# Hybrid encoder block on eight cores: the first norm's tiles are turned by DMA transposes instead of by TensorE

## The chip, the cores and the metric

The kernel runs on eight cores of one Trainium2 chip. Each core computes one of the eight sequences of the batch (4096 positions of width 1024) from beginning to end with no exchange between cores. The metric is the device time of the slowest core in microseconds (us), as the median of several executions.

Each core has TensorE (PE: matmuls, and transposes by a matmul with the identity), VectorE (DVE), ScalarE (ACT), GpSimd (POOL) and SyncE (SP). SP computes nothing: it issues DMAs, one after the other, and waits on semaphores between them. The 16 DMA engines of a core serve SP's queue and POOL's queue (which converts fp32 to bf16 on the way). Each engine is one in-order stream of instructions, and all ordering between engines is by semaphores written out by hand.

## The reference

For each sequence one layer is computed (shortened):

```
h = rmsnorm(x, norm1_g)               # x * rsqrt(mean(x^2) + eps) * g
q, k, v, u, g_attn, g_ssm = split(h @ w_in)
attn = windowed_gqa(rope(q), rope(k), v, sink)     # |i-j| <= 128
ssm  = bidirectional_s5(u, ...)
merged = sigmoid(g_attn) * (attn @ w_ab) + sigmoid(g_ssm) * (ssm @ w_sb)
x = x + merged @ w_out
x = x + swiglu(rmsnorm(x, norm2_g))
y = rmsnorm(x, norm_f_g)
```

Only the first line, and the way its result reaches the product with `w_in`, is touched by the change.

## The kernel before

The kernel runs five stages one after the other: projection, attention (with the tables of the state space layer), scan and gates, merge, feed-forward. The change lies in the projection, the first 215 us.

The projection goes over 32 tiles of 128 positions (`NT = 32`), in four blocks of eight tiles. A tile of x, 128 positions by 1024 channels in fp32 (512 KB), is loaded by SP into one of four buffers `xs4` (L1634). ACT squares and sums it (L317) and takes the root (L319); the squares themselves go into the bf16 buffer `xn` and are thrown away. DVE inverts the root (L323) and multiplies the tile by it into `xn` (L325), of which there are two, used in turn. The matmuls need the channels on the partitions, so PE turns `xn` with eight 128x128 transposes into a PSUM bank (L332), and DVE moves the result from PSUM to SBUF and multiplies it by the norm's weight (L337), which at this point is one number per partition and block of channels. The result is a 1024-channel by 128-position slice of `hTb`, a buffer that holds a block of eight tiles, twice.

From there PE makes q, k and v of a tile with 16 matmuls (L405 and L407, function `qkv`). DVE applies the rotary products (`rope`, L1050 to L1055), ACT copies the rest (L799, L801), and PE turns q and k (L418, L419, `qk_tr`), which DVE (L1066) and ACT (L805) copy out. The third product, `u`, is made for a whole block of tiles at a time (L433), spread over the tiles of the next block: none in block 0, then two pieces in the second and third tile of a block and one in each of the next four; the last and the first tile of a block instead have the transposes of u (L446) with their copies (L816 on ACT, L1077 on DVE). DVE also computes parts of the state space tables in tiles 10 to 24.

The order on each engine is written by hand and runs ahead by fixed distances. In the round of tile i, PE does the transposes of x tile i+1, then `qkv(i)`, then `qk_tr(i-1)`, then its pieces of u. ACT does the norm of tile i+3, then its part of `rope(i)`, the copy of k of tile i-1, and its copies of u. DVE does L337 for tile i+1, the norm of tile i+3 (L323, L325), `rope(i)`, the copy of q of tile i-1, and its copies of u. SP loads x tile by tile, each as soon as DVE has read the tile four before; after every eighth tile it stores the finished block of `hTb`, 2 MB, to HBM (`hTs`, L1647), where the gates stage reads it later. Early on SP also loads constants, and at tile 9 three tables (L1664). POOL loads `w_in` in two parts at the start (L1501).

Of the kernel before, what the change touches and what calls it, by code (L numbers as in the profile page):

```python
# [37 lines left out]
def build():  # L38
# [14 lines left out]
    gf_d = dram_in("gfb", [128, D])  # L53
    cst_d = dram_in("cst", [128, NCST])
# [15 lines left out]
    with st:  # L70
# [68 lines left out]
        xnA = [xn0, view(RA + 5120, [1024])]  # L139
        hTb = [view(R1, [8, 1024]), view(R1 + 16384, [8, 1024])]  # L140
# [128 lines left out]
        bc_in, ca_in, pre_done = sem("bc_in"), sem("ca_in"), sem("pre_done")  # L269
# [29 lines left out]
        sqn_done, rmn_done, rsn_done, xnn_done, nh_set = sem("sqn_done"), sem("rmn_done"), sem("rsn_done"), sem("xnn_done"), sem("nh_set")  # L299
# [6 lines left out]
        def xn_buf(t):  # L306
            return xnA[t % 2]
# [4 lines left out]
        def norm_act(t):  # L312
            xn = xn_buf(t)
            A.wait_ge(x_in[t % 4], 16 * (t // 4 + 1))
            if t >= 2:
                A.wait_ge(xtr_done, t - 1)
            A.activation(out=xn, in_=xs4[t % 4], func=AF.Square, accum_out=ssb[:, t:t + 1]).then_inc(sq_done, 1)  # L317
            A.wait_ge(sq_done, t + 1)
            A.activation(out=rsb[:, t:t + 1], in_=ssb[:, t:t + 1], func=AF.Sqrt, scale=1.0 / D, bias=EPS).then_inc(rms_done, 1)  # L319

        def norm_dve(t):
# [3 lines left out]
            DV.tensor_scalar(out=xn_buf(t), in0=xs4[t % 4], scalar1=rstd[:, t:t + 1], scalar2=None,  # L325
                             op0=ALU.mult).then_inc(xn_done, 1)

        def norm_pe(t, b):
            xn, pb = xn_buf(t), bankb(b)
            PE.wait_ge(xn_done, t + 1)  # L330
            for k in range(8):
                ins = PE.transpose(pb[:, k * 128:(k + 1) * 128], xn[:, k * 128:(k + 1) * 128], ident_b)  # L332
            ins.then_inc(xtr_done, 1)

        def norm_evac(t, b, dst, g):
            DV.wait_ge(xtr_done, t + 1)
            DV.tensor_tensor(out=dst, in0=bankb(b).rearrange("p (k c) -> p k c", k=8),  # L337
                             in1=g.unsqueeze(2).to_broadcast([128, 8, 128]), op=ALU.mult).then_inc(hT_done, 1)
# [45 lines left out]
        def pe_proj():  # L384
            def tr(i):
                if 2 <= i < 8:
                    PE.wait_ge(hT_done, i - 1)
                elif i >= 8:
                    PE.wait_ge(hT_done, i)
                norm_pe(i, tr_bank(i))  # L390

            def qkv(i):
                blk, s8 = i // 8, i % 8
                pq, pkv = bank(1 + 2 * (i % 2)), bank(2 + 2 * (i % 2))
                PE.wait_ge(hT_done, i + 1)
# [3 lines left out]
                for k in range(8):  # L399
                    if i == 0 and k == 4:  # L400
                        tr(1)
# [48 lines left out]
            tr(0)  # L450
            for i in range(NT):
                if 1 <= i < NT - 1:
                    tr(i + 1)
# [11 lines left out]
        def pe_attn():  # L465
# [78 lines left out]
            PE.wait_ge(cb2_in, 16)  # L544
# [250 lines left out]
        def act_proj():  # L795
# [24 lines left out]
            def pre_dt():  # L820
                A.wait_ge(c2_in, 16)
# [219 lines left out]
        def dve_proj():  # L1041
# [15 lines left out]
            def evac(i):  # L1057
                blk, s8 = i // 8, i % 8
                if blk >= 2:
                    DV.wait_ge(u_done, 8 * (blk - 1))  # L1060
                    DV.wait_ge(hT_out[blk % 2], 16)
                norm_evac(i, tr_bank(i), hTb[blk % 2][:, :, s8 * 128:(s8 + 1) * 128], gT[0])

# [94 lines left out]
            def coefs():  # L1158
                DV.wait_ge(ca_in, 16)
# [704 lines left out]
```

## Time and profile before

| What | us |
|---|---|
| Median of 3 runs | 1899.78 (1898.56 to 1901.45) |
| The profiled execution, its own time | 1896.12 |
| Its span (slowest core, core 7) | 1895.1 |
| Spans of the eight cores | 1888.1 to 1895.1 |
| TensorE busy | 1806.3 (95%) |
| VectorE busy | 861.1 (45%) |
| ScalarE busy | 674.3 (36%) |
| GpSimd busy | 450.0 (24%) |
| Projection, until attention's first matmul | 215.2 |

The profile is that of one execution on its slowest core. All times inside it count from the first instruction. "PEld" is the load of a matmul's stationary operand, which runs beside the matmuls. A matmul's end in the record is modelled and overlaps the next one's start, so the distance between starts is the better price. A row in the list of DMAs shows when SP or POOL issued a transfer; "to landing" is the time from there until its semaphore moved.

### The profile page before, as it was taken

To read this page: it belongs to the slowest core of one execution; us is meant where nothing else is said; L and a number is where in the kernel's file an instruction comes from. 1 tells how busy PE (TensorE), PEld (TensorE's weight loads), DVE (VectorE), ACT (ScalarE), POOL (GpSimd) and SP (SyncE) were. 2 spreads that over 40 slices of the span, in tenths; PEclk is the share of its full clock that TensorE was granted. 3 is DMA by queue.
4 is the path that set the end of the run, shared out by engine and by line. 5 is a ranking of instruction groups with operands and counts; after the bars stand their busy time and mean duration, and the time that the engine had idled before them with its cause. 6 is when DMAs were issued, how large, how long until landed. Compare 5 with 4: busy or idle time off the path is not lost.

```text
span 1895.1 us, 31221 instructions; the slowest of 8 cores (1888.1 to 1895.1 us)
## 1 busy us (share of the span) xinstructions
PE 1806.3 (95%) x10344; PEld 915.4 (48%) x10344; DVE 861.1 (45%) x1443; ACT 674.3 (36%) x1252; POOL 450.0 (24%) x465
## 2 busy tenths in 40 slices
PE   5999798799999989999999999999999999999998
PEld 3666455455555544444444444444444444444443
DVE  4887588646666616565723232322322223232222
ACT  3644498777787760001012121211212112121111
POOL 2000588636446514242520000000000000000000
PEclk9999899899999999999999999999999999999999
DMA  9533433675445468999696210202102021120201
GB/s 238 185 99 98 93 107 116 159 182 166 154 144 171 134 151 270 263 247 271 208 194 118 78 56 34 89 12 79 56 34 90 12 100 34 45 89 12 78 1 56
DMA packets 99085, 223.78 MB, mean 118 GB/s; under 512 B 22392, under 2 KB 57780, under 8 KB 92212
## 3 DMA queue, kind: packets, MB, share of 16 engines
q1 hardware_dynamic: 61012, 153.07, 24.9%
q0 software_dynamic: 24768, 28.88, 10.6%
q10 hardware_dynamic: 13152, 39.85, 5.5%
q8 instruction: 89, 1.46, 0.3%
q14 instruction: 64, 0.52, 0.1%
HBM read 174.07 MB, written 76.01 MB: 132 GB/s over the span
## 4 chain that ended last, share of the span: by engine, by line
PE 83%; DVE 4%; issue 4%; DMA 3%; ACT 3%; POOL 2%; SPq 1%; DVEq 0%; ACTq 0%; POOLq 0%
PE psum L783 16%; PE psum L764 16%; PE psum L769 16%; PE psum L593 10%; PE psum L704 6%; PE psum L718 6%; PE psum L433 2%; PE psum L473 2%; PE psum L690 2%; PE psum L610 1%; PE psum L476 1%; PE psum L405 1%; DMA tabs<-arena 1%; PE psum L494 1%; PE psum L747 1%
## 5 line engine op out<-in xcount | busy, mean ns | idle before, releaser
L764 PE MATMUL psum<-arena 128*128 128x512 bf16 x1408 | 332.6, 379 | 1.4 <-DVE arena L1430 1.3
L769 PE MATMUL psum<-arena 128*128 128x512 bf16 x1408 | 332.6, 379 | 0.0
L1466 DVE TENSOR_TENSOR arena<-psum,arena 128x512 bf16<-128x512 f32 x176 | 121.6, 691 | 425.3 <-PE psum L769 415.7
L783 PE MATMUL psum<-arena 128*128 128x512 bf16 x1408 | 305.2, 379 | 0.0
L1023 ACT ACTIVATE arena<-psum 128x512 f32<-128x512 f32 x176 | 104.8, 596 | 450.3 <-PE psum L764 448.6
L593 PE MATMUL psum<-arena 128*128 128x512 bf16 x1024 | 231.9, 379 | 9.9 <-ACT arena L933 9.7
L783 PEld LDWEIGHTS psum<-arena 128*128 128x128 bf16 x1408 | 137.8, 98 | 166.1
L769 PEld LDWEIGHTS psum<-arena 128*128 128x128 bf16 x1408 | 137.8, 98 | 166.1
L1583 POOL TENSOR_SCALAR arena<-arena 128x1 f32<-128x1 f32 x64 | 12.2, 190 | 863.6 <-ACT arena L1031 537.3
L764 PEld LDWEIGHTS psum<-arena 128*128 128x128 bf16 x1408 | 136.4, 98 | 161.4 <-issue 2.4
L593 PEld LDWEIGHTS psum<-arena 128*128 128x128 bf16 x1024 | 99.1, 98 | 118.9 <-issue 12.5
L1031 ACT ACTIVATE arena<-arena 128x1024 bf16<-128x1024 f32 x32 | 33.8, 1057 | 291.7 <-DVE arena L1478 291.7
L1478 DVE TENSOR_TENSOR arena<-psum,arena 128x512 f32<-128x512 f32 x64 | 44.3, 691 | 169.3 <-PE psum L783 169.3
L1601 POOL TENSOR_TENSOR arena<-arena 128x512 bf16<-128x512 f32 x64 | 82.6, 1292 | 151.6 <-DVE arena L1415 151.4
L704 PE MATMUL psum<-arena 128*128 128x512 bf16 x512 | 112.5, 379 | 1.8 <-DVE arena L1405 1.8
L718 PE MATMUL psum<-arena 128*128 128x512 bf16 x512 | 112.0, 379 | 1.7 <-POOL arena L1601 1.7
L874 ACT ACTIVATE arena<-psum 128x512 bf16<-128x512 f32 x188 | 100.1, 637 | 18.4 <-PE psum L476 18.4
L1255 DVE TENSOR_TENSOR arena<-arena 128x512 bf16<-128x512 f32 (+1 forms) x80 | 88.9, 1111 | 18.9 <-DMA tabs<-arena 9.6
L405 PE MATMUL psum<-arena 128*128 128x512 bf16 x256 | 89.2, 393 | 8.5 <-DMA arena<-w_in 7.6
L1415 DVE TENSOR_TENSOR arena<-psum,arena 128x512 f32<-128x512 f32 x128 | 87.4, 690 | 21.1 <-PE psum L704 20.1
L933 ACT ACTIVATE arena<-psum 128x512 f32<-128x512 f32 x128 | 75.9, 594 | 36.8 <-PE psum L593 29.7
L1529 POOL TENSOR_TENSOR arena<-arena 128x512 f32<-128x512 f32 x64 | 87.2, 1371 | 1.9 <-DVE arena L1255 1.9
(149 smaller groups left out, 2262.0 us busy)
## 6 DMA issues: line engine op xcount, KB each, us to landing
arena<-x SPq DMA_DIRECT2D x64, 512.0 KB, 6.9
arena<-x2s SPq DMA_DIRECT2D x64, 512.0 KB, 4.4
tabs<-arena SPq DMA_DIRECT2D x16, 1024.0 KB, 3.9
arena<-tabs SPq DMA_DIRECT2D x32, 512.0 KB
sgs<-arena ACTq DMA_DIRECT2D x16, 1024.0 KB, 6.9
arena<-sgs SPq DMA_DIRECT2D x16, 1024.0 KB, 10.7
x2s<-arena ACTq DMA_DIRECT2D x32, 512.0 KB, 8.4
y<-arena SPq DMA_DIRECT2D x32, 512.0 KB, 2.6
```

The costliest lines, as they stand in the source:

```text
L405: PE.matmul(pq, lhsT=lhs, rhs=wA[:, k, 0:512].rearrange("p (a j d) -> p j a d", a=2, j=4), start=k == 0, stop=k == 7)
L593: ins = PE.matmul(gate_bank(q), lhsT=wgc[m // 4][:, k, (m % 4) * 128:(m % 4 + 1) * 128], rhs=hTg[n % 2][:, k, :], start=k == 0, stop=k == 7)
L704: ins = PE.matmul(bank((6, 7, 0, 1)[q % 4]), lhsT=wbr[:, ki, mo * 128:(mo + 1) * 128], rhs=src[:, ki, cs], start=ki == 0, stop=ki == 3)
L718: ins = PE.matmul(bank(4 + half), lhsT=mgT[:, k, sub * 128:(sub + 1) * 128], rhs=wout[:, k, half * 512:(half + 1) * 512], start=k == 0, st ...
L764: ins = PE.matmul(bank(mo % 2), lhsT=wfg[mo // 4][:, k, ms], rhs=hh[:, k, :], start=k == 0, stop=k == 7)
L769: ins = PE.matmul(bank(2 + mo % 2), lhsT=wfu[mo // 4][:, k, ms], rhs=hh[:, k, :], start=k == 0, stop=k == 7)
L783: ins = PE.matmul(bank(4 + half), lhsT=aT[:, mo, sub * 128:(sub + 1) * 128], rhs=wfd[mo // 4][:, mo % 4, half * 512:(half + 1) * 512], sta ...
L874: A.activation(out=Pt[it % 2][d + 1], in_=bank(q % 3), func=AF.Exp, scale=0.125).then_inc(P_done, 1)
L1023: A.activation(out=sgf[mo % 2], in_=bank(mo % 2), func=AF.Silu).then_inc(sgf_done, 1)
L1255: return DV.tensor_tensor(out=out, in0=in0, in1=in1, op=op)
L1415: DV.tensor_tensor(out=t12[q % 4], in0=bank((6, 7, 0, 1)[q % 4]), in1=sgi[n % 2][br][:, mo, :], op=ALU.mult).then_inc(t12_done, 1)
L1466: DV.tensor_tensor(out=aT[:, mo, :], in0=bank(2 + mo % 2), in1=sgf[mo % 2], op=ALU.mult).then_inc(aT_done, 1)
```

## The change

The PE transposes, their PSUM banks and DVE's L337 are taken out. In their place SP issues one DMA transpose per tile, from `xn` (128 positions by 1024 channels, bf16, 256 KB) straight into the tile's slice of `hTb`. Since the weight can no longer be one number per partition, it is multiplied in ahead of the transpose: it is loaded as a new 512 KB fp32 tensor `g1b` (the weight repeated on all partitions), and DVE's `TENSOR_SCALAR` becomes a `SCALAR_TENSOR_TENSOR` with two fp32 operands in SBUF. `g1b` takes the place of the fourth x buffer. ACT's squares now wait until the transpose of the tile two before has landed (it reads the `xn` buffer they write), and PE's `qkv` waits for the landing too. In the third and fourth block the wait that a slice of `hTb` is free moves from DVE to SP. POOL's second part of `w_in` is released by the third x tile instead of the fourth.

```
@@ norm_act / norm_dve
-            A.wait_ge(x_in[t % 4], 16 * (t // 4 + 1))
+            A.wait_ge(x_in[t % 3], 16 * (t // 3 + 1))
             if t >= 2:
-                A.wait_ge(xtr_done, t - 1)
+                A.wait_ge(xT_in[t % 2], 16 * (t // 2))
...
-            DV.tensor_scalar(out=xn_buf(t), in0=xs4[t % 4], scalar1=rstd[:, t:t + 1], scalar2=None,
-                             op0=ALU.mult).then_inc(xn_done, 1)
-        def norm_pe(t, b):
-            xn, pb = xn_buf(t), bankb(b)
-            PE.wait_ge(xn_done, t + 1)
-            for k in range(8):
-                ins = PE.transpose(pb[:, k * 128:(k + 1) * 128], xn[:, k * 128:(k + 1) * 128], ident_b)
-            ins.then_inc(xtr_done, 1)
-        def norm_evac(t, b, dst, g):
-            DV.wait_ge(xtr_done, t + 1)
-            DV.tensor_tensor(out=dst, in0=bankb(b).rearrange("p (k c) -> p k c", k=8),
-                             in1=g.unsqueeze(2).to_broadcast([128, 8, 128]), op=ALU.mult).then_inc(hT_done, 1)
+            DV.scalar_tensor_tensor(out=xn_buf(t), in0=xs4[t % 3], scalar=rstd[:, t:t + 1], in1=g1b,
+                                    op0=ALU.mult, op1=ALU.mult).then_inc(xn_done, 1)
@@ pe_proj
-                PE.wait_ge(hT_done, i + 1)
+                PE.wait_ge(xT_in[i % 2], 16 * (i // 2 + 1))
...
-                if 1 <= i < NT - 1:
-                    tr(i + 1)
                 qkv(i)
@@ dve_proj
+            DV.wait_ge(c_in, 32)
             norm_dve(0)
-            DV.wait_ge(c_in, 16)
-            evac(0)
...
-                if i + 1 < NT:
-                    evac(i + 1)
@@ pool_program
-                    PL.wait_ge(x_in[3], 16)
+                    PL.wait_ge(x_in[2], 16)
@@ sp_program
+                if t >= 3:
+                    SP.wait_ge(xn_done, t - 2)
+                SP.dma_start(out=xs4[t % 3], in_=x_d[t * 128:(t + 1) * 128, :]).then_inc(x_in[t % 3], 16)
+            def turn_x(t):
+                blk, s8 = t // 8, t % 8
+                SP.wait_ge(xn_done, t + 1)
+                if blk >= 2 and s8 == 0:
+                    SP.wait_ge(u_done, 8 * (blk - 1))
+                    SP.wait_ge(hT_out[blk % 2], 16)
+                SP.dma_start_transpose(out=hTb[blk % 2][:, :, s8 * 128:(s8 + 1) * 128], in_=xn_buf(t)).then_inc(xT_in[t % 2], 16)
...
+            for t in range(1, NT):
+                if t + 2 < NT:
+                    load_x(t + 2)
+                turn_x(t)
+                if t == 7:
                     for dst, src in ((B1t, B1_d), (B2t, B2_d), (CN, CT2_d)):
...
+                if t >= 10 and t % 8 == 2:
+                    spill_h((t - 10) // 8)
```

SP's queue at the start of the kernel, before. `x`, `cst` and `cstb` are the tile and the constants; `wA_in0` says that the first half of the first part of `w_in` is there.

```order
L1634 DMA arena<-x 128x1024 [waits barrier_Pool_Activation_PE_DVE_SP_release]
L1654 DMA arena<-cstb 128x128
L1655 DMA arena<-cst 128x104
L1634 DMA arena<-x 128x1024
L1634 DMA arena<-x 128x1024 [waits wA_in0]
L1634 DMA arena<-x 128x1024
L1657 DMA arena<-cst 128x1315
L1658 DMA arena<-cstb 128x1152
L1634 DMA arena<-x 128x1024 [waits xn_done] x6
```

The same queue of the changed kernel:

```order
0 L1599 DMA arena<-x 128x1024 [waits barrier_Pool_Activation_PE_DVE_SP_release]
1 L1624 DMA arena<-g1b 128x1024
2 L1625 DMA arena<-cst 128x104
3 L1626 DMA arena<-cstb 128x128
4 L1599 DMA arena<-x 128x1024
5 L1607 DMA_TRANSPOSE arena<-arena 128x8x128 [waits xn_done]
6 L1599 DMA arena<-x 128x1024 [waits wA_in0]
7 L1631 DMA arena<-cst 128x1315
8 L1632 DMA arena<-cstb 128x1152
9 L1599 DMA arena<-x 128x1024 [waits xn_done]
10 L1607 DMA_TRANSPOSE arena<-arena 128x8x128 [waits xn_done]
11 L1599 DMA arena<-x 128x1024 [waits xn_done]
```

`g1b` now stands ahead of the small constants and the second tile, and the transpose of tile 1 (row 10) stands behind two x tiles and both large constants.

One round of VectorE in block 0, before: its work for the next tile (L337), the norm of the tile three ahead, `rope`, and the copy of q.

```order
30 L337 TENSOR_TENSOR arena<-psum,arena 128x8x128 [waits xtr_done]
31 L323 RECIPROCAL arena<-arena 128x1 [waits rms_done]
32 L325 TENSOR_SCALAR arena<-arena 128x1024 [waits rstd_done]
33 L1050 TENSOR_TENSOR arena<-psum,arena 128x160 [waits qkv_done,qktr_done]
34 L1051 TENSOR_TENSOR arena<-psum,arena 128x160
35 L1054 TENSOR_TENSOR arena<-arena 128x10x8 [waits rope_prod]
36 L1055 TENSOR_TENSOR arena<-arena 128x10x8
37 L1066 COPY arena<-psum 128x512 [waits qktr_done]
```

The same round of the changed kernel:

```order
26 L322 RECIPROCAL arena<-arena 128x1 [waits rms_done]
27 L324 SCALAR_TENSOR_TENSOR arena<-arena 128x1024 [waits rstd_done]
28 L1025 TENSOR_TENSOR arena<-psum,arena 128x160 [waits qkv_done,qktr_done]
29 L1026 TENSOR_TENSOR arena<-psum,arena 128x160
30 L1029 TENSOR_TENSOR arena<-arena 128x10x8 [waits rope_prod]
31 L1030 TENSOR_TENSOR arena<-arena 128x10x8
32 L1034 COPY arena<-psum 128x512 [waits qktr_done]
```

The instruction behind `xtr_done` is gone, and the multiplication between ACT's root and `rope` is the two-operand one. On TensorE the eight transposes ahead of each `qkv` are gone and nothing else moves.

## Rows read from the trace of the kernel before

**Rows 1.** Busy time of each engine in four stretches, of the projection
```profile
core 7: us, PE busy (x) PEld busy (x) DVE busy (x) ACT busy (x) POOL busy (x), PEclk, DMA share, GB/s
0.00:24.70 24.70, 7.91 (x40) 4.28 (x40) 5.18 (x9) 6.69 (x13) 7.08 (x18) 1.00 0.91 199
24.70:58.20 33.50, 28.82 (x232) 17.94 (x233) 25.53 (x63) 17.79 (x47) 3.10 (x6) 1.00 0.99 287
58.20:188.00 129.80, 122.62 (x890) 81.88 (x888) 101.34 (x227) 69.70 (x156) 1.79 (x2) 0.97 0.38 110
188.00:215.20 27.20, 22.97 (x155) 15.07 (x154) 9.99 (x23) 8.13 (x15) 7.01 (x2) 0.94 0.83 167
```

**Rows 2.** Groups by line, projection: busy us, mean ns | idle before, releasers
```profile
L337 DVE TENSOR_TENSOR arena<-psum,arena 128x1024 bf16<-128x1024 bf16 x32 | 39.0, 1217 | 4.3 <-PE psum L332 2.9 <-DVE arena L1099 0.5 <-DVE arena L1120 0.3
L325 DVE TENSOR_SCALAR arena<-arena 128x1024 bf16<-128x1024 f32 x32 | 24.1, 753 | 3.8 <-DVE arena L323 0.5
L332 PE MATMUL psum<-arena 128*128 128x128 bf16 x256 | 21.1, 229 | 14.8 <-DVE arena L325 8.7 <-DVE arena L337 6.0
```

**Rows 3.** Waits, who for whom, 56 to 200 us: total, times, longest
```profile
PE psum L332 <- DVE arena L337: 5.1, 6, 2.3
```

**Rows 4.** TensorE in order of time around tile 19: start, duration
```profile
124.78 0.61 PE L332 MATMUL psum<-arena 128*128 128x128 bf16 x8 [0.73 <-DVE arena L337]
125.22 0.38 PE L405 MATMUL psum<-arena 128*128 128x512 bf16 x1
...
127.82 0.39 PE L418 MATMUL psum<-arena 128*128 128x128 bf16 x4
128.05 0.22 PE L419 MATMUL psum<-arena 128*128 128x128 bf16 x1
128.10 1.90 PE L433 MATMUL psum<-arena 128*128 128x512 bf16 x8
129.84 0.61 PE L332 MATMUL psum<-arena 128*128 128x128 bf16 x8
```

**Rows 5.** ACT and DVE in order of time, one round of block 0
```profile
48.32 1.06 ACT L317 ACTIVATE arena<-arena 128x1024 bf16<-128x1024 f32 x1
...
49.87 0.16 DVE L323 RECIPROCAL arena<-arena 128x1 f32<-128x1 f32 x1 [0.67 <-ACT arena L319]
50.14 0.75 DVE L325 TENSOR_SCALAR arena<-arena 128x1024 bf16<-128x1024 f32 x1
50.81 0.32 DVE L1050 TENSOR_TENSOR arena<-psum,arena 128x160 f32<-128x160 f32 x1
...
51.45 0.56 ACT L799 CAST arena<-psum 128x480 bf16<-128x480 f32 x1 [1.68 <-DVE arena L1051]
...
52.28 0.27 ACT L805 COPY arena<-psum 128x128 bf16<-128x128 bf16 x1
52.44 1.06 ACT L317 ACTIVATE arena<-arena 128x1024 bf16<-128x1024 f32 x1
```

**Rows 6.** DVE groups by line and shape, from 1300 us on
```profile
L1482 DVE SCALAR_TENSOR_TENSOR arena<-arena 128x1024 f32<-128x1024 f32 x22 | 28.3, 1285 | 53.8 <-POOL arena L1586 53.8
```

**Rows 7.** TensorE in order of time: `qkv` of tiles 0, 1, 9 and 31 begins
```profile
14.69 0.59 PE L405 MATMUL psum<-arena 128*128 128x512 bf16 x1 [6.17 <-DMA arena<-w_in]
...
24.77 0.38 PE L405 MATMUL psum<-arena 128*128 128x512 bf16 x1 [0.53 <-DVE arena L337]
...
58.23 0.38 PE L405 MATMUL psum<-arena 128*128 128x512 bf16 x1
...
188.00 0.38 PE L405 MATMUL psum<-arena 128*128 128x512 bf16 x1
```

**Rows 8.** DMA queues, 0 to 24 us: packets, MB, share of 16 engines
```profile
q0 software_dynamic: 1152, 1.57, 48.5%
q1 hardware_dynamic: 1107, 3.09, 41.7%
```

**Rows 9.** The same, 24 to 50 us, and 50 to 90 us
```profile
q1 hardware_dynamic: 1772, 6.09, 69.9%
...
q1 hardware_dynamic: 1256, 6.19, 52.4%
```

**Rows 10.** The same, 215 to 340 us (tables and small stores)
```profile
DMA packets 12578, 11.53 MB, mean 92 GB/s; under 512 B 10840, under 2 KB 11275, under 8 KB 11275
...
q1 hardware_dynamic: 12555, 11.25, 27.1%
```

**Rows 11.** SP's issues in order of time, 14 to 25 us
```profile
14.62 0.80 SPq L1634 DMA_DIRECT2D arena<-x  x2
15.47 0.64 SPq L1657 DMA_DIRECT2D arena<-cst  x1
16.15 0.43 SPq L1658 DMA_DIRECT2D arena<-cstb  x1
```

**Rows 12.** Landing: constants (issues view), x tiles (source view of L1634)
```profile
arena<-cst SPq DMA_DIRECT2D x1, 657.5 KB, 9.4
arena<-cstb SPq DMA_DIRECT2D x1, 288.0 KB, 9.4
...
DMA to landing us min/median/max: 3.3/4.9/11.6
```

More of the change, by code:

```diff
@@ L53, in build @@
     gf_d = dram_in("gfb", [128, D])
+    g1_d = dram_in("g1b", [128, D])
     cst_d = dram_in("cst", [128, NCST])
@@ L139, in build @@
         xnA = [xn0, view(RA + 5120, [1024])]
+        g1b = xs4[3]
         hTb = [view(R1, [8, 1024]), view(R1 + 16384, [8, 1024])]
@@ L313, in norm_act @@
             xn = xn_buf(t)
[L314 removed]
+            A.wait_ge(x_in[t % 3], 16 * (t // 3 + 1))
             if t >= 2:
[L316 to L317 removed]
+                A.wait_ge(xT_in[t % 2], 16 * (t // 2))
+            A.activation(out=xn, in_=xs4[t % 3], func=AF.Square, accum_out=ssb[:, t:t + 1]).then_inc(sq_done, 1)
             A.wait_ge(sq_done, t + 1)
@@ L1502, in pool_program @@
                                  in_=win_d[kc * 128:(kc + 1) * 128, c0:c0 + w]).then_inc(wu_in if c0 else wA_in[kc // 4], 16)
-            PL.wait_ge(xtr_done, NT)
+            for k in range(2):
+                PL.wait_ge(xT_in[k], 16 * 16)
             for c in range(2):
@@ L1645, in spill_h @@
             def spill_h(blk):
-                SP.wait_ge(hT_done, 8 * (blk + 1))
+                for k in range(2):
+                    SP.wait_ge(xT_in[k], 64 * (blk + 1))
                 SP.dma_start(out=hT_d[blk], in_=hTb[blk % 2]).then_inc(hT_out[blk % 2], 16)
-            for t in range(NT):
-                if t == 2:
-                    SP.wait_ge(wA_in[0], 64)
-                load_x(t)
-                if t == 0:
-                    SP.dma_start(out=cstb[:, 0:128], in_=cstb_d[:, 0:128]).then_inc(cb_in, 16)
-                    SP.dma_start(out=cst[:, 0:NC0], in_=cst_d[:, 0:NC0]).then_inc(c_in, 16)
-                if t == 3:
-                    SP.dma_start(out=cst[:, NC0:NCST], in_=cst_d[:, NC0:NCST]).then_inc(c2_in, 16)
-                    SP.dma_start(out=cstb[:, 128:NCSTB], in_=cstb_d[:, 128:NCSTB]).then_inc(cb2_in, 16)
-                if t == 28:
+            load_x(0)
+            SP.dma_start(out=g1b, in_=g1_d).then_inc(c_in, 16)
+            SP.dma_start(out=cst[:, 0:NC0], in_=cst_d[:, 0:NC0]).then_inc(c_in, 16)
+            SP.dma_start(out=cstb[:, 0:128], in_=cstb_d[:, 0:128]).then_inc(cb_in, 16)
+            load_x(1)
+            turn_x(0)
+            SP.wait_ge(wA_in[0], 64)
+            load_x(2)
+            SP.dma_start(out=cst[:, NC0:NCST], in_=cst_d[:, NC0:NCST]).then_inc(c2_in, 16)
+            SP.dma_start(out=cstb[:, 128:NCSTB], in_=cstb_d[:, 128:NCSTB]).then_inc(c2_in, 16)
+            for t in range(1, NT):
+                if t + 2 < NT:
+                    load_x(t + 2)
+                turn_x(t)
+                if t == 26:
                     SP.wait_ge(pre_done, 1)
-                    SP.dma_start(out=sgf1, in_=CT1_d).then_inc(ca_in, 16)
-                if t == 9:
+                    SP.dma_start(out=sgf1, in_=CT1_d).then_inc(bc_in, 16)
+                if t == 7:
                     for dst, src in ((B1t, B1_d), (B2t, B2_d), (CN, CT2_d)):
                         SP.dma_start(out=dst.rearrange("p a b -> p (a b)"), in_=src).then_inc(bc_in, 16)
-                if t >= 12 and t % 8 == 4:
-                    spill_h((t - 12) // 8)
+                if t >= 10 and t % 8 == 2:
+                    spill_h((t - 10) // 8)
             spill_h(3)
@@ L1850 @@
         "w_out": f(w_out)[0], "w_fg": f(w_ffn_gate)[0], "w_fu": f(w_ffn_up)[0], "w_fd": f(w_ffn_down)[0],
+        "g1b": np.ascontiguousarray(np.broadcast_to(f(norm1_g).reshape(1, D), (128, D))),
         "gfb": np.ascontiguousarray(np.broadcast_to(f(norm_f_g).reshape(1, D), (128, D))),
```

43 lines of the change are left out of this document (11 added, 32 removed).

## The prediction

> **What bounds the kernel now.** I looked first at the stretches of the projection, the only stage that the change touches. From tile 9 on TensorE is busy 122.6 of 129.8 us while the DMA engines stand at 0.38; in block 0 (24.7 to 58.2 us) TensorE has gaps and the DMA engines stand at 0.99 [rows 1]. So two things must be asked: what paces block 0, and whether anything follows TensorE closely afterwards. The order of time answers the first. One round of ACT and DVE in block 0 is a closed loop: ACT's squares (48.32), DVE's reciprocal (49.87), its multiplication (50.14), `rope` (50.81), ACT's copies (51.45 to 52.28), the next squares (52.44), 4.12 us [rows 5]. DVE's L337 lies beside ACT's squares and is not in this loop. The tiles follow at (58.23 - 24.77) / 8 = 4.18 us [rows 7]. For the second: a TensorE round with one piece of u takes 129.84 - 124.78 = 5.06 us, of which the transposes are 125.22 - 124.78 = 0.44 [rows 4]. The loop of ACT and DVE with a copy of u on ACT (about 0.6) would be 4.7, right behind it.
>
> After the projection attention starts with TensorE without a gap and the later stages are unchanged, so what the projection gains or loses goes to the end.
>
> **What is removed.** 32 times eight transposes at 0.44 us are 14.1 us of TensorE, and 39.0 us of L337 on DVE; TensorE waited 5.1 us in all for L337 after 56 us [rows 2 to 4]. Were TensorE the only limit, that would be up to 19 us gained.
>
> **What is added on DVE.** The multiplication had one SBUF tile as input and took 0.75 us [rows 2]. The feed-forward's final norm has the new form, two fp32 tiles of 1024 in SBUF: 1.285 us [rows 6]. Its output is fp32 and here bf16; I take it as it is, +0.53 us. It lies in the loop: 4.12 becomes 4.65. Lower bound: it stays at 0.75, as if the second operand were free.
>
> **The price of a transpose.** No row shows one. I call T the time that its 256 KB (0.262 MB) hold SP's ring. Below: they move like x tiles. From 50 to 90 us SP's queue took 52.4% of 40 us = 21.0 us for 6.19 MB, 295 KB/us [rows 9]: T = 0.9, an x tile (0.524 MB) 1.8, a store of a block (2.1 MB) 7.1. Otherwise they move in rows of a 128x128 block, 256 B each, so 1024 pieces; that is an assumption. The stretch with mostly small packets had 12,555 packets in 27.1% of 125 us times 16 engines = 542 us, 43 ns each [rows 10]: 1024 x 43 ns / 16 = 2.8 us. Above: the converting loads of `w_in`, 1152 packets in 48.5% of 24 x 16 us = 162 ns each [rows 8]: 10.3 us. I take 2.8, since that row is the one with pieces under 512 B, and keep 0.9 and 10.3 for the range. Landing adds what is fixed: an x tile alone lands in 3.3 us [rows 12], minus 1.8 = 1.5.
>
> The Trainium skill (Advanced Engine Details and Errata, X-Bar Transpose (TRN2)) says such DMAs are as fast as ordinary ones; by that T would be the lower bound. Its page VectorE: DVE Perf Modes (The three transpose paths) gives 1309 ns for one 128x128 block by DMA against 390 ns on TensorE; eight in a row would be an estimate of 10.5 us by that page, and the time that of the long case below. The sum uses neither.
>
> **The start.** `g1b` is 0.524 MB ahead of what follows in a full set of DMA engines. SP's queue took 10.0 us of engine time for 3.09 MB there [rows 8]: +1.7 us on the arrival of `w_in`, so on tile 0 (14.69, rows 7) and on everything SP issues after it. Now tile 1: its transpose stands behind x 2, both large constants and x 3. These same transfers were issued from 14.62 to 16.15 and the last landed 9.4 us later, at 25.5 [rows 11, 12]. Moved by 1.7 that is 27.3, plus T: `qkv(1)` at 30.1 instead of 24.8. **+5.3** (with T = 0.9: +3.4).
>
> **Block 0.** While `w_in` still loads, SP's queue moves 6.09 MB in 26 us [rows 9], an x tile per 2.2 us; with T a tile costs the ring 5.0. Four tiles at 5.0 instead of 4.18: **+3.4**. The next four run at the loop's 4.65: **+1.9**. The three tables (1.31 MB, 4.4 us of the ring) stand before the transpose of tile 8; part is covered by the lead of the transposes: **+2** (0 to 4.4). So tile 9 starts 12.6 us later.
>
> **Tiles 9 to 31.** Per eight tiles TensorE's rounds and the loops compare as follows. Before, two tiles with two pieces of u 6.80, four with one 5.06, two with none are set by the loop with its copy, 5.12: 44.1 us. After: 6.36 twice; with one piece the loop is later than TensorE's 4.62, 5.25 where ACT copies u, 4.65 where DVE does; 5.65 twice: 43.8. The transposes' 0.44 us are given back to the lengthened loop. **-0.8** for 22 tiles. Of the 5.1 us of waits for L337 I count half, since the loop is next: **-2.5**. The ring must carry 1.8 + T + 7.1/8 = 5.5 us per tile against 129.8/22 = 5.9 available: it fits, but each of three block stores stands 7.1 us long ahead of a load and a transpose on which ACT's squares of two tiles later wait, and `rope` behind them: **+4** (0 to 10). At tiles 16 and 24 the transpose may be issued only when the last piece of u of the older block is done; from there TensorE has `qkv` 2.60, `qk_tr` 0.28 and two times 0.44 ahead, 3.8 us, against a landing of 1.5 + 2.8 = 4.3, and ACT's squares queue behind it: **+2.4** for both.
>
> **Sum.** 5.3 + 3.4 + 1.9 + 2 - 0.8 - 2.5 + 4 + 2.4 = +15.7 us. The profiled execution took 1896.1, which gives 1911.8; the median of the runs stands 3.7 above that execution, so the forecast for the median is 1899.8 + 15.7 = 1915.
>
> **Rivals.**
> *Short transposes.* T = 0.9: start +3.4, block 0 +3.8 (eight tiles at 4.65), afterwards -0.8 - 2.5: +3.9, 1904. For it: the ring is 38% busy after block 0. It stays a little slower than before, because the loop is longer.
> *Faster, by a cheap multiplication.* If the new operation takes 0.75 us like the old and T = 0.9, the loop stays at 4.12. Then block 0 costs nothing more, the rounds after it are 12.7 + 9.4 + 9.2 + 10.2 = 41.6 against 44.1 per eight tiles, -6.8 for 22, and all 5.1 us of the waits go: 3.4 - 6.8 - 5.1 = -8.5, 1891. It decides below about 1.12 us per multiplication, where the two short cases cross zero. Against it: 1.285 us at 22 instances [rows 6].
> *Long transposes.* The ring becomes the bound above T = 5.9 - 1.8 - 0.9 = 3.2, and each further us costs 31. With T = 5 that is +56 on top of the forecast, about 1970. With T = 10.3: 31 tiles at 12.1 plus 21 for stores and 4 for tables are 400 us from 27.3, then the 27.2 after tile 31 [rows 1]: the projection would end at 456 instead of 215, 2140.
> *The waits are hidden anyway.* The unloading of DVE helps only in tiles 10 to 24, where it also computes tables; more than the 5.1 us of recorded waits cannot come from there.
>
> **Chances and range.** Forecast case (T from 1.8 to 3.5, +9 to +28): 0.42. Short: 0.27, of which 0.17 falls within 0.2% of before (3.8 us, about what a measurement of this kernel can tell) and 0.10 above. Faster: 0.12. Long: 0.19. That is faster 0.12, same 0.17, slower 0.71. For the range I leave out the lower part of the faster case (0.08) and T above 5 (0.12): 1895 to 1968.
>
> **What would show it.** Right: `qkv(1)` near 30, `qkv(9)` near 71; the new multiplication at 1.25 to 1.3 us; rounds of ACT and DVE in block 0 at 4.65 or more; `qkv` waiting for the DMA in block 0 and behind the stores; attention starting near 231. Wrong: a transpose that lands in 2 to 3 us, a multiplication under 1.1, or ACT's squares and `qkv` waiting for a transpose in every tile, with the DMA share near 1 after block 0, which would mean the long case.

## The result: 1913.7 us, 0.7% slower, and the profile after

| | before | changed |
|---|---|---|
| Median (11 runs each) | 1900.50 | 1913.73 |
| Ratio | | 1.0073, 95% interval 1.0058 to 1.0089 |
| Profiled execution, own time | 1896.12 | 1910.71 |
| Attention's first matmul | 215.2 | 228.1 |

Nearly the whole difference lies in the projection: attention starts 12.9 us later, and all that stands behind it takes 1681.6 us instead of 1679.9. (In two of the eleven runs of each kernel the cores of one die show a lower clock and the time is above 2170 us; the medians of the table include them, the ratios leave them out, and the medians without them are 1899.78 and 1912.56.)

Part 3 of the page and the source view of the transpose (duration of an issue, then the landing) give the price that no row of before could:

```profile
q1 hardware_dynamic: 94948, 161.99, 27.3%
...
L1607 SPq DMA_TRANSPOSE arena<-arena x32: 1232/1241/4897, 10.5 to 192.1; - x32
...
  PE psum L383: 29.5, 4
  ACT arena L316: 16.3, 6
...
DMA to landing us min/median/max: 3.0/3.7/13.2
```

SP's queue was busy 27.3% of 1909.7 us = 521.4 us instead of 24.9% of 1895.1 = 471.9. Less 1.7 for `g1b`, a transpose held the engines (521.4 - 471.9 - 1.7) / 32 = 1.5 us. The packets are 33,936 more; 32 x 1024 would be 32,768. The bytes are 8.92 MB more, 0.52 of them `g1b`'s, and the rest over 32,768 packets is 256 B each. So the transposes do move in 1024 pieces of 256 B, as assumed, but at 23 ns each and not 43. This is a mean over crowded and empty stretches: around the transpose issued at 181.8 us, with nothing beside it, 1056 packets took 68.4% of 2 x 16 us, 21 ns each. One lands in 3.0 us when nothing is beside it, and in up to 13.2.

The multiplication, by line, in the projection (compare [rows 2] and [rows 6]), and the loop of ACT and DVE in order of time ([rows 5]):

```profile
L324 DVE SCALAR_TENSOR_TENSOR arena<-arena 128x1024 bf16<-128x1024 f32 x32 | 41.1, 1284 | 3.3
```

```profile
47.38 1.06 ACT L316 ACTIVATE arena<-arena 128x1024 bf16<-128x1024 f32 x1
48.93 0.16 DVE L322 RECIPROCAL arena<-arena 128x1 f32<-128x1 f32 x1 [1.80 <-ACT arena L318]
49.20 1.28 DVE L324 SCALAR_TENSOR_TENSOR arena<-arena 128x1024 bf16<-128x1024 f32 x1
50.40 0.32 DVE L1025 TENSOR_TENSOR arena<-psum,arena 128x160 f32<-128x160 f32 x1
...
51.03 0.56 ACT L774 CAST arena<-psum 128x480 bf16<-128x480 f32 x1 [2.21 <-DVE arena L1026]
...
51.87 0.27 ACT L780 COPY arena<-psum 128x128 bf16<-128x128 bf16 x1
52.03 1.06 ACT L316 ACTIVATE arena<-arena 128x1024 bf16<-128x1024 f32 x1
```

From squares to squares it is 52.03 - 47.38 = 4.65 us, where it was 4.12. DVE now waits 1.8 us for ACT in each round instead of 0.67: it has been relieved of L337, and that relief is idle time, since the loop passes through its longer multiplication.

TensorE's waits over the projection, as groups by line: for the transposed tile, and for ACT's copy of k ahead of `qk_tr` (the latter was 6.2 us before):

```profile
L383 PE MATMUL psum<-arena 128*128 128x512 bf16 x256 | 92.4, 403 | 29.5 <-DMA arena<-arena 29.5
...
L396 PE MATMUL psum<-arena 128*128 128x128 bf16 x128 | 12.5, 221 | 22.8 <-ACT arena L780 22.8
```

29.5 us in four waits, 21.0 of it before the very first matmul. After block 0 TensorE never waits for a transpose; it waits for the loop instead. The stretches ([rows 1]) say the same:

```profile
core 6: us, PE busy (x) PEld busy (x) DVE busy (x) ACT busy (x) POOL busy (x), PEclk, DMA share, GB/s
0.00:30.40 30.40, 4.70 (x16) 2.10 (x16) 4.34 (x6) 5.34 (x10) 9.82 (x23) 0.97 0.99 203
30.40:72.80 42.40, 28.87 (x168) 15.66 (x168) 20.82 (x55) 18.40 (x48) 0.00 (x0) 0.90 0.90 212
72.80:201.30 128.50, 115.00 (x721) 72.32 (x719) 87.32 (x205) 70.38 (x159) 1.79 (x2) 0.96 0.73 187
201.30:228.10 26.80, 22.57 (x155) 14.96 (x153) 10.57 (x23) 8.12 (x15) 7.01 (x2) 0.94 0.70 113
```

The stretches are cut at the same tiles as before (1, 9, 31). The middle one is 128.5 us long, 1.3 us shorter than before, with 7.6 us less work on TensorE in it.

The start of `qkv` of some tiles and of attention, in us, read from TensorE's order of time in this kernel and all that follow, makes the comparisons below short:

| kernel | tile 0 | 1 | 2 | 5 | 9 | 31 | attention | tiles 9 to 31 |
|---|---|---|---|---|---|---|---|---|
| before | 14.7 | 24.8 | 28.1 | 41.3 | 58.2 | 188.0 | 215.2 | 129.8 |
| changed | 21.0 | 30.5 | 38.4 | 52.6 | 72.9 | 201.3 | 228.1 | 128.5 |
| e1_mult_only | 16.0 | 26.1 | 32.5 | 46.8 | 65.5 | 197.5 | 225.6 | 131.9 |
| e2_plain_mult | 22.1 | 31.3 | 39.3 | 52.0 | 70.9 | 192.3 | 220.7 | 121.3 |
| e3_dma_from_10 | 14.4 | 24.7 | 30.9 | 43.6 | 60.8 | 186.7 | 214.9 | 125.9 |
| e4_twice | 22.5 | 41.6 | 47.3 | 61.9 | 84.8 | 214.5 | 242.6 | 129.7 |
| e5_dma_from_2 | 14.6 | 30.4 | 36.2 | 50.7 | 71.8 | 202.7 | 230.9 | 130.9 |
| e6_dma_from_10_plain | 14.3 | 24.1 | 29.1 | 41.7 | 58.2 | 180.0 | 208.4 | 121.8 |
| e7_no_g1b | 20.4 | 30.2 | 38.4 | 51.1 | 69.5 | 190.5 | 217.5 | 121.1 |
| e8_weight_pool | 14.7 | 24.8 | 28.1 | 41.3 | 57.8 | 196.2 | 224.5 | 138.4 |
| e9_weight_dve | 14.3 | 24.6 | 30.4 | 41.5 | 58.0 | 185.6 | 212.4 | 127.6 |
| e10_weight_dve_bf16 | 14.6 | 25.0 | 29.8 | 42.0 | 58.5 | 183.8 | 212.5 | 125.4 |
| e11_turn0_first | 19.5 | 35.0 | 39.9 | 54.0 | 72.6 | 200.6 | 229.5 | 128.0 |
| e12_w_later | 22.0 | 29.1 | 33.9 | 52.7 | 71.9 | 200.6 | 227.6 | 128.7 |

Each row is one core, the slowest of one execution, and the eight cores of an execution differ: `qkv(1)` starts at 23.7 to 25.3 before and at 27.7 to 30.5 in the changed kernel, tile 9 at 57.0 to 58.8 and at 70.1 to 74.3. Up to tile 9 the programs of e8 and e9 are the same, and yet tile 2 starts at 28.1 in one and at 30.4 in the other, where TensorE ran `qkv(1)` at the lower of its two clock levels. Differences of 1 or 2 us between two rows are therefore not to be trusted. As the median of the eight cores attention starts at 213.9 before, 226.2 in the changed kernel, 224.9 in e1, 219.6 in e2, 208.4 in e6, 214.1 in e9 and 211.5 in e10.

### The profile page after: what moved, and what is told of

The parts are those of the page before. It is cut to its first block, busy times and chain, and to the rows that moved or that the text cites. A ratio compares the mean times of both kernels' runs of the same rounds, so it can differ in the third digit from the quotient of the medians.

```text
span 1909.7 us, 30626 instructions; the slowest of 8 cores (1901.1 to 1909.7 us)
## 1 busy us (share of the span) xinstructions
PE 1796.1 (94%) x10088; PEld 901.8 (47%) x10088; DVE 842.5 (44%) x1411; ACT 674.9 (35%) x1252; POOL 450.1 (24%) x465
## 3 DMA queue, kind: packets, MB, share of 16 engines
q1 hardware_dynamic: 94948, 161.99, 27.3%
q0 software_dynamic: 24768, 28.88, 10.5%
## 4 chain that ended last, share of the span: by engine, by line
PE 80%; DMA 5%; DVE 4%; issue 4%; ACT 3%; POOL 2%; SPq 1%; DVEq 0%; ACTq 0%; POOLq 0%
PE psum L758 16%; PE psum L739 15%; PE psum L744 15%; PE psum L568 10%; PE psum L693 6%; PE psum L679 6%; PE psum L411 2%; DMA arena<-arena 2%; PE psum L448 2%; PE psum L665 2%; PE psum L585 1%; DMA arena<-kps 1%; PE psum L451 1%; ACT arena L316 1%; PE psum L469 1%
## 5 line engine op out<-in xcount | busy, mean ns | idle before, releaser
L1549 POOL TENSOR_SCALAR arena<-arena 128x1 f32<-128x1 f32 x64 | 12.2, 190 | 864.3 <-ACT arena L1006 536.8
L383 PE MATMUL psum<-arena 128*128 128x512 bf16 x256 | 92.4, 403 | 29.5 <-DMA arena<-arena 29.5
L908 ACT ACTIVATE arena<-psum 128x512 f32<-128x512 f32 x128 | 75.8, 593 | 37.3 <-PE psum L568 29.8
```

Source lines behind the costliest of these rows:

```text
L383: PE.matmul(pq, lhsT=lhs, rhs=wA[:, k, 0:512].rearrange("p (a j d) -> p j a d", a=2, j=4), start=k == 0, stop=k == 7)
```

## The experiments

Ten of the twelve kernels are cut from one text: the changed kernel, with the old functions put back and a choice for each tile. `BY_DMA` is the set of tiles turned by DMA, `FUSED` the set with the new multiplication, `NB` the number of x buffers, `G_LOAD` whether `g1b` is loaded at the start, `G_AT` the tile after which it is loaded instead. With all 32 tiles in both sets it is the changed kernel, with both empty and `NB = 4` the kernel before. Each diff below is against the settings of the changed kernel. e11 and e12 are the changed kernel with one edit.

### Which part costs: the multiplication or the transpose

```
-BY_DMA = set(range(32))
+BY_DMA = set()
```

> All tiles turned by TensorE and copied out by a plain DVE copy, as before, but with the new multiplication (g1b loaded first, three x buffers). Theory A (terms of the sum): the start moves by at most 1.7 us for g1b, block 0 runs at the longer loop of 4.65 us per tile (+3.8 us to tile 9), and afterwards the rounds with one piece of u fall behind the loop (+1.4 us per eight tiles, +3.9): about +9 us against before, roughly two thirds of what the whole change costs. Rival B (the loss is the waiting for transposes by DMA): at most +2 us.

Measured: 1.0053 of before (1.0032 to 1.0074), +10 us. Tile 9 starts 7.3 us late and the stretch behind it is 2.1 us longer. Without a single DMA transpose, the kernel has lost three quarters of what the change costs. Rival B falls. But the multiplication is not all of it. Here are ACT's squares of tile 3, before and in e1:

```profile
22.80 1.06 ACT L317 ACTIVATE arena<-arena 128x1024 bf16<-128x1024 f32 x1 [0.43 <-DMA arena<-x]
27.24 1.06 ACT L344 ACTIVATE arena<-arena 128x1024 bf16<-128x1024 f32 x1 [3.53 <-DMA arena<-x]
```

In the changed queue x tile 3 stands behind both large constants (rows 6 to 9 of the list above), and the step from tile 1 to tile 2 is 6.4 us here instead of 3.3. Together with 1.3 us at tile 0, some 4 of the 7.3 us come from `g1b` and the new order of the loads. From tile 2 to tile 9 the longer multiplication costs 2.9 us, and with the 2.1 behind it about 5 in all.

```
-FUSED = set(range(32))
+FUSED = set()
```

> The changed kernel with the old one-operand multiplication; the norm's weight is left out of the computation, g1b is still loaded. Theory A: the loop of ACT and DVE is back at 4.12 us, so block 0 gets about 3 us shorter and tiles 9 to 31 about 6 us: 8 to 9 us below the changed kernel, about 1905. Rival B (waits for the transposes' landing set the pace): within 2 us of the changed kernel.

Measured: 1.0017 of before (0.9999 to 1.0035), +3.2 us, and so about 10.6 us below the changed kernel; 8 to 9 was expected. The trace puts 2.0 us of it before tile 9 and 7.2 between tiles 9 and 31; up to attention 1.6 are lost again, which leaves 7.4. Rival B falls here too: with transposes landing just as late (3.0 least, 3.7 median, 13.2 at most) the time follows the multiplication.

```
-BY_DMA = set(range(32)); FUSED = set(range(32)); G_AT = 0
+BY_DMA = set(range(10, 32)); FUSED = BY_DMA; G_AT = 3
```

> Tiles 0 to 9 are turned by TensorE with the old multiplication, tiles 10 to 31 by DMA with the new one; g1b is loaded after tile 3. Theory A: the start and block 0 are as before, and from tile 10 on the DMA way costs nothing or gains the 1.5 us that the changed kernel's trace shows between tile 9 and attention: before minus 0 to 3 us. Rival B (the transposes cost in each tile): a third to two thirds of the loss remains, +5 to +9 us against before.

Measured: 1.0003 of before (0.9986 to 1.002). Behind tile 9 it gained 3.9 us by the trace, and lost 2.5 before it. The DMA way costs nothing where the DMA engines are not full, even with the long multiplication. The 2.5 us arise between tiles 1 and 2, and none of them is a transpose's: ACT waits 3.6 us for x tile 3, as in e1, and TensorE ran the first matmuls of `qkv(1)` at the lower of its two clock levels, an L443 every 0.64 us instead of 0.32.

### How much the ring matters

```
-TWICE = 0
+TWICE = 24
...
+                if t < TWICE:
+                    spare = QT[:, 28 + 2 * (t % 2):30 + 2 * (t % 2), :].rearrange("p a (k c) -> p (a k) c", k=4)
+                    SP.dma_start_transpose(out=spare, in_=xn_buf(t)).then_inc(xT_in[t % 2], 16)
```

> The changed kernel with each transpose of tiles 0 to 23 issued a second time into unused memory, and everything that waits for a transpose waiting for both. Theory A as predicted (a transpose holds the ring 2.8 us): 1.8 + 5.6 + 0.9 exceeds the 5.9 us per tile, so more than 24 x 2.4 = 58 us on top of the changed kernel. Theory A' (1.5 us, from the trace of the changed kernel's share of DMA time): 1.8 + 3.0 + 0.9 just fits, the loss comes while the DMA engines are full at the start and behind the block stores, +8 to +20 us. Rival C (landing is mostly fixed time, the ring hardly matters): below +5 us.

Measured: 1.0129 of before (1.0105 to 1.0154), 10.6 us above the changed kernel. That is theory A', and it settles that 2.8 us was too much: at that price the ring (SP's queue on the 16 DMA engines) would have set every tile. Tile 9 starts 11.9 us later than in the changed kernel, while the 22 tiles behind it take 129.7 instead of 128.5. The spare room of the ring after block 0 takes a second transpose per tile almost for nothing.

### The start

```
-BY_DMA = set(range(32)); FUSED = set(range(32)); G_AT = 0
+BY_DMA = set(range(2, 32)); FUSED = BY_DMA; G_AT = 1
```

> The changed kernel with tiles 0 and 1 turned by TensorE (old multiplication, weight multiplied in on the way out) and g1b loaded after tile 1's norm; tiles 2 to 31 by DMA. Theory A (the start costs because tiles 0 and 1 must pass the full DMA engines behind g1b, x 1 and the constants): tiles 0 and 1 start as before, but the loss of crowding moves to tiles 2 and 3 in part; in block 0 the loop of 4.65 stays. Tile 9 starts 6 to 10 us later than before instead of 14.6; total about +5 to +9 us against before. Rival B (the first tiles' loss is covered later anyway): no better than the changed kernel, +13.

Measured: 1.0056 (1.0041 to 1.0072), +10.6 us. Tile 0 is early again, but tile 1 starts at 30.4 and tile 9 at 71.8, 13.6 us late and not 6 to 10. Tile 1 is turned by TensorE here, so its delay is no transpose's. DVE's order has the multiplication of tile 2, which needs `g1b`, ahead of L377 for tile 1, and `g1b` now comes behind the constants:

```profile
27.84 1.28 DVE L358 SCALAR_TENSOR_TENSOR arena<-arena 128x1024 bf16<-128x1024 f32 x1 [4.85 <-DMA arena<-g1b]
30.40 0.58 PE L446 MATMUL psum<-arena 128*128 128x512 bf16 x1 [9.14 <-DVE arena L377]
```

So the edit put a second delay in the place of the one that it removed, and the run does not tell what the first two transposes cost. What it shows is the rest: from tile 1 to tile 9 it takes 41.4 us, where the changed kernel takes 42.4 and the kernel before 33.4.

```
-FUSED = set(range(32)); G_LOAD = True
+FUSED = set(); G_LOAD = False
```

> The changed kernel with the old multiplication and without the load of g1b; the norm's weight is left out of the computation. Against the run with the old multiplication and g1b still loaded it shows g1b's load alone. Theory A: tile 0 starts 3 to 5 us earlier (about 18 instead of 22), since the first norm need not wait for g1b and its transpose has one transfer less ahead, and tile 1 1.7 us earlier; total 1.7 to 4 us below that run. Rival B (tile 1's landing, behind the constants, sets everything): 0 to 1 us.

Measured: 1.0005 (0.9989 to 1.002), about 2.3 us below the run with the old multiplication and `g1b`. That is within what was expected in all, though the two intervals overlap, but not by the steps: tile 0 gained 1.6 us and not 3 to 5. Here the transpose of tile 0 was issued at 7.63, three microseconds sooner, and it landed at 20.2, hardly sooner than the 20.8 of the changed kernel. The DMA view of this kernel from 8 to 20 us shows what it was up against, packets, MB and share of the engines, first POOL's queue with `w_in`, then SP's:

```profile
q0 software_dynamic: 998, 1.35, 74.3%
q1 hardware_dynamic: 1202, 0.81, 36.5%
...
arena<-arena SPq DMA_TRANSPOSE x2, 12.9
```

POOL's queue had three quarters of the engines with 998 packets, 74.3% of 12 x 16 us / 998 = 143 ns each. A transpose has 1024 / 16 = 64 packets per engine. If each of them takes its turn behind one of POOL's, that is 64 x 0.143 = 9.2 us plus the 3.0 of an undisturbed one, 12.2 against the 12.9 that the row gives for the two transposes issued there. Two runs bear on this.

```
-            load_x(1)
             turn_x(0)
+            load_x(1)
```

> The changed kernel with the transpose of tile 0 issued ahead of the load of x 1. Theory A (in the full DMA engines each of the transpose's small packets takes its turn behind one of w_in's, so what stands ahead of it in SP's own queue matters little): tile 0's transpose lands within 1.5 us of where it did (21 us), tile 1 comes later by the later x 1; total 0 to +5 us against the changed kernel. Rival B (SP's own queue is what it waits for): it lands 2 to 4 us earlier, total unchanged or better.

Measured: 1.0075 (1.0046 to 1.0105), level with the changed kernel. With nothing of SP's own ahead of it the transpose of tile 0, issued at 10.9, still took 8.3 us; it landed 1.5 us earlier, at the edge of what theory A allowed and short of rival B's 2 to 4. Tile 1 came 4.6 us later, and at tile 9 the two kernels are level (72.6 and 72.9).

The packets of this run show how the delay is made up. The first row is 10.9 to 15.5 us, the other two 15.5 to 19.2, when the transpose had landed:

```profile
q0 software_dynamic: 535, 0.73, 107.9%
...
q1 hardware_dynamic: 1119, 0.52, 73.8%
q0 software_dynamic: 188, 0.24, 41.0%
```

For 4.6 us SP's queue moved no packet at all. Then the transpose went through beside only 188 of POOL's packets. An undisturbed transpose (the one issued at 181.8 us in the changed kernel) moves nothing for 1.1 us and is through 2 us later. So most of the delay stands ahead of the first packet, and the sum of 64 turns, 12.2 us, came near the measured 12.9 by chance. Of the two transposes in that row, moreover, the second waited for something else. In the changed kernel the transpose of tile 1 was issued at 17.1 and landed 13.2 us later; the first row is 20.1 to 24.9 us there, the other two 25 to 28:

```profile
q1 hardware_dynamic: 505, 1.77, 103.2%
...
q1 hardware_dynamic: 1084, 0.46, 112.5%
q0 software_dynamic: 27, 0.03, 6.6%
```

In the first stretch POOL's queue moved nothing and SP's own moved large packets, x 2, the constants and x 3; the small ones followed. That transpose stood behind SP's own transfers, as the prediction had it.

```
-                    PL.wait_ge(x_in[2], 16)
+                    PL.wait_ge(x_in[2], 32)
```

> The changed kernel with the second part of w_in released by x tile 5 instead of x tile 2, some 20 us later. Theory A (transposes land late wherever GpSimd's queue is loading beside them): landings of the tiles 2 to 4 fall from about 9 to 4 us, tile 3 starts 4 to 6 us earlier, and tiles 5 to 8 land late instead; at tile 9 and in the total within 3 us of the changed kernel, or up to 4 us better if the lead of later tiles covers some. Rival B (the early loss is the transposes' own): no tile moves by more than 1 us.

Measured: 1.0062 (1.0035 to 1.009), 2.1 us below the changed kernel, which the interval cannot tell from nothing. The transpose of tile 2 lands in 4.6 us instead of 12.6, that of tile 4 in 10.9 instead of 3.5. Tile 3 starts at 38.6 instead of 43.4, then tile 4 comes 9.1 us after it, and at tile 9 the gain is 1.0. Late landings follow POOL's second loads when these are moved. So for tiles 2 to 5 e12 shows that the loads are the cause; the way in which they delay is not shown. While the packets of tile 2 moved in the changed kernel (30.5 to 37.5 us) there were 1046 of POOL's and 1138 of SP's, about one for one, but in e11 there were six of SP's for one of POOL's.

### Versions that keep the loop short

```
-BY_DMA = set(range(32)); FUSED = set(range(32)); NB = 3; G_LOAD = True
+BY_DMA = set(range(10, 32)); FUSED = set(); NB = 4; G_LOAD = False
```

> Tiles 0 to 9 by TensorE, four x buffers and the order of loads as before, no g1b; tiles 10 to 31 by DMA with the old multiplication, the norm's weight left out of the computation in them. Theory A (turning by DMA is worth 8 us after tile 9 if the multiplication stays cheap, as the previous runs' traces show): start and block 0 as before, 7 to 9 us less afterwards, about 1892. Rival B (the gain of the cheap multiplication belongs to block 0 or to the start): within 3 us of before.

Measured: 0.9968 (0.9952 to 0.9985), 6 us below before. Behind tile 9 it takes 121.8 us instead of 129.8, as expected. So turning by DMA is worth 8 us there by the trace, and the whole kernel gains 3 to 9 by its interval, if the weight costs nothing. The next three try to pay for the weight outside the loop, after the transpose, in place:

```
+        def weight(eng, t):
+            blk, s8 = t // 8, t % 8
+            h = hTb[blk % 2][:, :, s8 * 128:(s8 + 1) * 128]
+            eng.wait_ge(xT_in[t % 2], 16 * n_dma(t, t % 2))
+            eng.tensor_tensor(out=h, in0=h, in1=gT[0].unsqueeze(2).to_broadcast([128, 8, 128]), op=ALU.mult).then_inc(hm_done, 1)
```

> Tiles 0 to 9 by TensorE as before, tiles 10 to 31 by DMA after the old multiplication, and the weight multiplied into the turned slice by GpSimd, in place, out of the loop of ACT and DVE. Nothing is left out. Theory A (the gain comes from keeping the multiplication in the loop short, and GpSimd has 5 to 6 us per tile for an operation of about 2.6): as with the weight left out, 5 to 8 us below before, about 1893. Rival B (2.6 us more until a slice is ready uses up the transposes' lead, so matmuls wait): within 3 us of before. Rival C (GpSimd slows DVE beside it): likewise, with longer DVE operations in the profile.

Measured: 1.0042 (1.0027 to 1.0057), +8 us: theory A falls, rival C holds. GpSimd's operation takes only 1.9 us, but DVE's multiplication from 60 to 190 us, by line and shape, is twice as long as its 753 ns before, and the order of time shows when:

```profile
L371 DVE TENSOR_SCALAR arena<-arena 128x1024 bf16<-128x1024 f32 x21 | 31.6, 1505 | 2.2
```

```profile
78.38 1.89 POOL L342 TENSOR_TENSOR arena<-arena 128x1024 bf16<-128x1024 bf16 x1 [4.70 <-DMA arena<-arena]
78.59 2.23 DVE L371 TENSOR_SCALAR arena<-arena 128x1024 bf16<-128x1024 f32 x1
...
84.09 1.90 POOL L342 TENSOR_TENSOR arena<-arena 128x1024 bf16<-128x1024 bf16 x1 [3.82 <-DMA arena<-arena]
...
84.67 1.86 DVE L371 TENSOR_SCALAR arena<-arena 128x1024 bf16<-128x1024 f32 x1
```

Both times DVE's operation ends 0.55 us after GpSimd's: at 80.82 and 86.53, GpSimd's at 80.27 and 85.99. Of the 21 multiplications the seven that met no operation of GpSimd took 0.75 as ever, the other fourteen 1.9 on average.

```
-AFTER_ON = "pool"
+AFTER_ON = "dve"
```

> The same with the weight multiplied in by DVE, in place in SBUF, where its copy out of PSUM stood before. Theory A: outside the loop it costs only where DVE itself is the limit, in the tiles with table work; TensorE still saves 0.44 us per tile: 2 to 6 us below before, less gain than on GpSimd. Rival B (only taking work off DVE gains anything): within 2 us of before if the operation takes 1.2 us as the copy did.

Measured: 1.0005 (0.9995 to 1.0015). The operation took 1.217 us, exactly what the copy out of PSUM with the same broadcast operand took. Its 22 tiles are 2.2 us shorter than before on the slowest core, at the lower edge of theory A, but the runs show nothing of it, nor do the eight cores together: attention starts at 214.1 as their median, and at 213.9 before. Rival B is the better account.

```
+            g = gx if GX_AT else gT[0].unsqueeze(2).to_broadcast([128, 8, 128])
...
+                if GX_AT and i == GX_AT:
+                    DV.tensor_copy(out=gx, in_=gT[0].unsqueeze(2).to_broadcast([128, 8, 128])).then_inc(hm_done, 1)
```

> As the run with the weight multiplied in by DVE after the transpose, but with the weight spread out once, in tile 5, into a dense bf16 tile, so that both operands and the result are dense bf16 in SBUF. Nothing is left out. Theory A (DVE's 1.217 us per tile is what ate the gain, and the dense form runs at least 1.7 times as fast, 0.5 to 0.7 us): 3 to 6 us below before, between that run (0.0) and the one with the weight left out (-6). Rival B (the dense form is no faster): within 2 us of before.

`gx` lies where the q of the last two tiles is written much later. By line and shape, over the projection:

```profile
L347 DVE TENSOR_TENSOR arena<-arena 128x1024 bf16<-128x1024 bf16 x22 | 15.1, 685 | 6.3 <-DMA arena<-arena 5.5 <-DVE arena L1156 0.3 <-DVE arena L1159 0.3
```

Measured: 0.9981 (0.9966 to 0.9997), 3.6 us below before, with all of the computation in it. The dense operands bring 1.217 down to 0.685 us. As the median of the cores attention starts 2.4 us earlier than before. (The table's 212.5, level with e9, is the slowest core, which ran the last stretch of the projection at a granted clock of 0.88, e9's at 0.94.) This version beats both kernels, by little: its interval ends just short of no change and touches that of e9.

## Why the prediction was right, and where its terms were off

The forecast was +15.7 us; the medians give +13.2 and the ratio 11 to 17.

- **The loop.** Right to the hundredth: 4.65 us per round in block 0, with a multiplication of 1.284 us. e2 shows that this is the largest part, 7.4 us by the trace and 10.6 by the runs; in e1 it is about 5 of 10 us. Between tiles 9 and 31 the transposes' 0.44 us on TensorE are given back to it (121.3 us in e2, 128.5 in the changed kernel). The wait of TensorE for ACT's copy of k rose from 6.2 to 22.8 us, which is where the work taken off TensorE went.
- **The start.** `qkv(1)` was forecast at 30.1 and came at 30.5. The way was the forecast one: behind the constants and x 3 in SP's own queue. x 3 was issued at 16.6 and landed at 27.1 (forecast 27.3), the transpose at 30.3. That both numbers fit so closely is partly luck, since on the other seven cores `qkv(1)` starts at 27.7 to 29.9. What the forecast lacked was tile 0. I had it move by 1.7 us for `g1b`; it moved by 6.3, because its transpose needed 10.3 us to land next to POOL's loads. TensorE had `qkv(0)` behind it almost 5 us before tile 1 landed, so what set the start was tile 1. The upper bound that I had taken from the packets of `w_in`, also 10.3 us, is near only by chance: from 15.1 to 20.3 us, while the transpose's packets moved, SP's took 39 ns each and not 162, and the first 4.6 us passed before any of them.
- **The price T.** I took 2.8 us; it is 1.5. The number of pieces was right, the 43 ns each, from a stretch whose packets included 8 KB ones, was too high. The lower bound of 0.9 was nearer. The Trainium skill (Advanced Engine Details and Errata, X-Bar Transpose (TRN2)) has these DMAs as fast as ordinary ones. The trace does not agree: 0.262 MB in 1.5 us is 175 KB/us against 295 for the x tiles of [rows 9]. The Trainium skill (VectorE: DVE Perf Modes, The three transpose paths) gives 1309 ns for one 128x128 block. Eight times that, the estimate of 10.5 us in the prediction, does not carry over: all eight blocks together land in 3.0 us.
- **Block 0 from tile 1 on.** Forecast +3.4, +1.9 and +2, so 7.3; measured 72.9 - 30.5 less 58.2 - 24.8 is +9.0. 4.6 us of it come in the one step from tile 1 to tile 2, whose transpose took 12.6 us beside POOL's second loads; the ring did not set 5.0 us for each of four tiles, as forecast, but the loop took over from tile 3 on. In e1, without any transpose, the same step is already 3.0 us longer than before, by the late x tile 3; the forecast had no term for either. From tile 7 to tile 9, past the three tables, it takes 11.0 us, 1.7 more than two rounds of the loop and near the 2. In the same stretch the granted clock was 0.90 instead of 1.00: after its waits TensorE ran `qkv(1)` and most of `qkv(2)` at the lower of its two levels, an L383 every 0.63 us.
- **Tiles 9 to 31.** Forecast +3.1, measured -1.3. The failed term is the +4 for the block stores. Behind the store at tile 10 the transpose of tile 11 took 9.1 us to land, so the collision is there, but the two next rounds are 6.4 and 4.6 us, no longer than before, and ACT waited for transposes 4.7 us in the whole stretch. The lead of two tiles covers the late landing. The two block starts cost about 1.5 us (tile 16) and 1.2 (tiles 24 to 26), near the 2.4.

In the sum, by the trace: +5.7 at tile 1 (forecast 5.3), +9.0 in block 0 (7.3), -1.3 to tile 31 (+3.1) and -0.4 up to attention, 12.9 us where 15.7 were forecast (the parts are rounded). The stores, too high by 4, stood against the step to tile 2, which was too low, and in block 0 a T that was too high stood in for a landing beside POOL's loads that the forecast did not have. So the sum agrees better than its parts, and that is luck.

The short case, T = 0.9, would have been 1904. With T at 1.5 it is nearer than the forecast's own premise; what it lacked is the crowded start. The faster case could be run in part: with the multiplication at 0.75 us, e7 came out level with before and not 8.5 us below it, since the start costs about 11 us until tile 9; behind tile 9 it gained 8.7 us, less than the 11.9 of that case. The long case falls with e4.

What was not tried: the transposes' packets made larger or fewer next to POOL's loads, and POOL's first loads moved away from tile 0. So it stays open what holds a transpose's first packet back beside these loads. Nor was x tile 3 put ahead of the constants in the changed kernel.

## What to carry to other kernels

Before taking work off an engine, look for the loop that runs through it: here DVE lost its longest operation and gained nothing, because the replacement lengthened by 0.5 us an operation on the closed path of ACT and DVE, while the removed one had lain beside it. Do not put a transfer that others wait for behind full DMA engines, whichever queue fills them: the transpose that lands in 3 us alone took 8 to 13 us there, and from tile 10 on, with two tiles of lead, it cost nothing (e3) or paid (e6, e10). When an edit is to remove one delay, look in the trace whether it brought another, as `g1b` did in e5. Where an operand can be made dense bf16 once, do it before moving the operation to another engine.

## What the runs showed of the hardware

- A DMA transpose of 128x1024 bf16 within SBUF: 1024 packets, 1.24 us of SP's queue to issue, 1.5 us of all DMA engines (changed kernel). It lands in 3.0 us alone; beside GpSimd's converting loads in 8.3 (tile 0 of e11), 10.3 and 12.6 us (tiles 0 and 2 of the changed kernel); behind four transfers of its own queue in 13.2 (tile 1), and behind a block store in 9.1 (tile 11). In e11 SP's queue moved no packet for the first 4.6 of the 8.3 us.
- GpSimd's operation beside DVE's `TENSOR_SCALAR` from fp32 to bf16 holds it up for nearly its whole length (0.75 to 2.23 us, e8), while the few operations of DVE on PSUM that met one kept their times (0.31 for L1102's products, 0.69 for L1128's copies).
- `SCALAR_TENSOR_TENSOR` with two fp32 tiles of 1024 columns takes the same with bf16 output (1.284) as with fp32 (1.285). A bf16 `TENSOR_TENSOR` of 1024 with a broadcast fp32 operand takes 1.217 us from SBUF as from PSUM, and 0.685 with a dense bf16 operand (e9, e10).
